# Norms by halves of the tokens around two feed-forward layers, and the gate and up blocks loaded ahead of the modulation's

**Profiler page.** One profiled execution on the slowest core, in us unless ns is written; L12 is line 12 of the kernel. 1 busy time (PEld: TensorE's weight loads), 2 busy tenths in 40 slices (PEclk: granted clock), 3 DMA queues, 4 the chain that ended last, 5 costly groups with the idle time before them and its releaser, 6 DMA issues.

```text
span 2846.2 us, 39295 instructions
## 1 busy us (share of the span) xinstructions
PE 2670.6 (94%) x14668; PEld 2147.4 (75%) x14668; DVE 1271.7 (45%) x1904; ACT 663.0 (23%) x1255; POOL 1335.5 (47%) x862
## 2 busy tenths in 40 slices
PE   7989999989999989889989999999879998899997
PEld 6667777767777768666868888888667876778886
DVE  6941222262222244444354444444666554455545
ACT  2221000031000023566131100000445543211112
POOL 6356555535555554133545444433353311676661
PEclk9999999999999999899989999999999998999998
DMA  5124444434444432000111111121101100223331
GB/s 189 45 82 154 142 147 147 142 115 137 145 144 140 142 117 67 23 1 1 47 43 60 59 59 59 59 66 59 38 30 44 44 29 23 78 93 96 96 95 53
DMA packets 67369, 235.57 MB, mean 83 GB/s; under 512 B 8144, under 2 KB 9552, under 8 KB 67152
## 3 DMA queue, kind: packets, MB, share of 16 engines
q1 hardware_dynamic: 65792, 233.64, 25.5%
q10 hardware_dynamic: 1488, 0.69, 0.1%
HBM read 232.21 MB, written 2.10 MB: 82 GB/s over the span
## 4 chain that ended last, share of the span: by engine, by line
PE 84%; DVE 7%; issue 4%; ACT 2%; POOL 2%; DMA 1%; DVEq 0%; SPq 0%; ACTq 0%; POOLq 0%
PE ps L589 65%; PE ps L1083 2%; PE ps L1055 2%; PE ps L780 2%; PE ps L982 2%; PE ps L744 2%; PE ps L968 1%; PE ps L1105 1%; POOL X L566 1%; PE ps L708 1%; DVE X L1952 1%; DVE Alo L1572 1%; DMA raw<-in_stream 1%; DVE tmp L1565 1%; PE ps L789 1%
## 5 line engine op out<-in xcount | busy, mean ns | idle before, releaser
L460 POOL TENSOR_SCALAR whi<-raw 128x1024 fp32r<-128x1024 f32 x332 | 364.4, 1098 | 1188.6 <-DMA raw<-in_stream 1188.4
L462 POOL TENSOR_TENSOR wlo<-raw,whi 128x1024 fp32r<-128x1024 f32 x332 | 813.7, 2451 | 27.7
L589 PE MATMUL ps<-Ahi,whi 128*128 128x512 f32 (+1 forms) x2128 | 727.5, 373 | 37.4 <-DVE Alo L1572 17.2
L589 PE MATMUL ps<-Alo,whi 128*128 128x512 f32 (+1 forms) x2128 | 719.5, 369 | 0.0
L589 PE MATMUL ps<-Ahi,wlo 128*128 128x512 f32 (+1 forms) x2128 | 719.0, 369 | 0.0
L589 PEld LDWEIGHTS ps<-Ahi,whi 128*128 128x128 f32 x2128 | 375.4, 190 | 129.7 <-issue 22.5
L589 PEld LDWEIGHTS ps<-Ahi,wlo 128*128 128x128 f32 x2128 | 375.0, 190 | 68.2
L589 PEld LDWEIGHTS ps<-Alo,whi 128*128 128x128 f32 x2128 | 375.3, 190 | 66.4 <-issue 0.7
L589 PE MATMUL ps<-hhi,whi 128*128 128x512 f32 x1120 | 376.1, 373 | 19.1 <-DVE X L1952 18.2
L589 PE MATMUL ps<-hhi,wlo 128*128 128x512 f32 x1120 | 372.7, 370 | 0.0
L589 PE MATMUL ps<-hlo,whi 128*128 128x512 f32 x1120 | 370.3, 367 | 0.0
(11 more groups left out here) (267 smaller groups left out, 2839.4 us busy)
## 6 DMA issues: line engine op xcount, KB each, us to landing
raw<-in_stream SPq DMA_DIRECT2D x428, 512.0 KB, 3.8
X<-in_xT SPq DMA_DIRECT2D x2, 1024.0 KB, 6.5
arena<-in_dft SPq DMA_DIRECT2D x1, 2048.0 KB, 16.7
out_xT<-X SPq DMA_DIRECT2D x2, 1024.0 KB, 4.3
X<-in_ctxT SPq DMA_DIRECT2D x1, 1024.0 KB, 19.1
w<-in_stream SPq DMA_DIRECT2D x2, 512.0 KB, 4.3
vec<-in_vec SPq DMA_DIRECT2D x1, 364.5 KB, 7.5
arena<-in_fmap SPq DMA_DIRECT2D x1, 256.0 KB, 12.2
```

What stands on the lines that cost most here:

```text
L460: pool.tensor_scalar(whi[:, s, part], raw[:, s, part], 1.0, 1.0, ALU.mult, ALU.mult).then_inc(sem("w_hi"), 1)
L462: pool.tensor_tensor(wlo[:, s, part], raw[:, s, part], whi[:, s, part], ALU.subtract).then_inc(sem("w_split"), 1)
L589: mm = pe.matmul(dst[c], w[:, b % RING, off:off + P], rhs(k, part, c0, n), start=(k == 0 and w is whi and part == 0), stop=(k == kn - 1 an ...
```

**Old kernel.**

| | before |
|---|---|
| time, median of 3 runs (lowest to highest) | 2850.11 us (2848.12 to 2853.12) |
| the profiled execution: time, span of the core | 2848.06 us, 2846.2 us |
| granted TensorE clock, mean | 0.97 |
| PE busy | 2670.6 us, 94% |
| DVE, ACT, POOL busy | 1271.7 us, 663.0 us, 1335.5 us |
| the chain of waits, by engine | PE 84%, DVE 7%, issue 4%, ACT 2%, POOL 2%, DMA 1% |
| TensorE waiting for `Alo` (L1572, norm before attention) | 17.2 us in 6 waits |
| TensorE waiting for `wlo` (L462) | 10.8 us in 3 waits |
| `raw<-in_stream` | 428 loads of 512 KB, median 3.8 us to landing |

**Task.**

```python
def rmsnorm(x, g):
    inv = lax.rsqrt(jnp.mean(x * x, axis=-1, keepdims=True) + RMS_EPS)
    return x * inv * g

def swiglu_ffn(h, w_gate, w_up, w_down):          # 1024 -> 2816 -> 1024
    return (jax.nn.silu(h @ w_gate) * (h @ w_up)) @ w_down

# first_block, x is 512 tokens x 1024 features, two layers:
#   layer 0 mixes with Fourier and convolution heads, layer 1 with centred pools
    x = x + y                                      # layer 0: y = concat([ya, yb]) @ w_out_ab
    h = rmsnorm(x, norm_ffn_g[layer])
    x = x + swiglu_ffn(h, ffn_w_gate[layer], ffn_w_up[layer], ffn_w_down[layer])
# after layer 1: x = rmsnorm(x, final_g), the input of second_block

# second_block, ctx is 256 tokens x 1024 features, two layers:
    mod_x = jax.nn.silu(c) @ w_ada[i] + b_ada[i]   # six shifts, scales and gates
    mod_c = jax.nn.silu(c_ctx) @ w_ada[i] + b_ada[i]
    hx = x * (1.0 + sc1) + sh1
    hc = ctx * (1.0 + csc1) + csh1
    # layer 0: keys and values of hx and hc (2 heads of 64 each), queries, rotary turns,
    # windowed attention, then the projection; layer 1: differential attention
    x = layer_norm(alpha * x + g1 * ax, ln1_g[i], ln1_b[i])
    fx = sqrelu_mlp(x * (1.0 + sc2) + sh2, mlp_w1[i], mlp_w2[i])
    x = layer_norm(alpha * x + g2 * fx, ln2_g[i], ln2_b[i])
```

**Modification.** The stream order of each feed-forward's first four blocks becomes gate, up, modulation, modulation, and the first feed-forward's first up block `U0` is loaded and split in the arena, over `upad`, `conv` and `pf`. TensorE runs the first gate and up columns before the two modulation blocks. The norm `n2` before the first feed-forward and the norm `n5` before attention run in two halves of 256 tokens, woven into the last matmuls ahead of them (the end of the output projection, the last down block), which also run by halves. The first feed-forward's gate and up columns then run by halves; keys and values run together in three parts of 256 columns (first half, context, second half). `n5`'s residual scaling moves from VectorE to GpSimd. The diff, cut:

```diff
+HALF_T = T // 2
+PART_COLS = {"n2": [(0, HALF_T), (HALF_T, HALF_T)], "n5": [(0, HALF_T), (HALF_T, HALF_T)]}
+LAST_DOWN = (4, 5, 0, 1, 2, 3)
+KV_PARTS = ((0, HALF_T, 0), (T, C, 1), (HALF_T, HALF_T, 0))
...
+U0 = B_FF[0] + 1
+def in_stream(b):
+    for first in B_FF:
+        if 0 <= b - first < 4:
+            return first + (b - first + 2) % 4
+    return b
...
+            sp.wait_ge(*when("z_done", HEADS_A))
+            for half in range(2):
+                part = slice(half * HALF, (half + 1) * HALF)
+                sp.wait_ge(*when("w_split", SPLITS[U0 - RING] + half + 1))
+                sp.dma_start(u0[:, part], ins["stream"][in_stream(U0), :, part]).then_inc(sem(f"raw{U0 % RING}{half}"), 16)
...
-                for b in (B0 + 2, B0 + 3):
-                    split_block(b)
+                for half in range(2):
+                    split(B0 % RING, half, 16 * (B0 // RING) + 16, SPLITS[B0 + (f == 0)] + half + 1)
+                if f:
+                    split_block(B0 + 1)
...
-            split_run(B_KV, ring_end(B_WOA))
+            split_run(B_KV, B_WQA + 2)
+            pool.wait_ge(*when("n5_kept", 1))
+            for i in range(KT):
+                pool.tensor_tensor(X[:, i, 0:T], X[:, i, 0:T], rstd[:, 0:T], ALU.mult).then_inc(sem("n5_x"), 1)
+            split_block(B_WQA + 2)
+            for i in range(KT):
+                pool.wait_ge(*when("n5_x", i + 1))
+                pool.tensor_scalar(X[:, i, 0:T], X[:, i, 0:T], rg[:, 0, i:i + 1], 1.0, ALU.mult, ALU.mult)
+                pool.tensor_scalar(X[:, i, T:TT], X[:, i, T:TT], ALPHA, 1.0, ALU.mult, ALU.mult).then_inc(sem("n5_res"), 1)
+            split_run(B_WQA + 3, ring_end(B_WOA))
...
-            wout(range(8), 6, KT)
+            wout(range(4), 6, KT)
+            wout_half(0, (4, 5))
+            part_sums("n2", 0, range(0, 4))
+            wout_half(0, (6, 7))
+            wout_half(1, (4, 5))
+            part_sums("n2", 0, range(4, 8))
+            wout_half(1, (6, 7))
+            part_back("n2", 0)
+            part_sums("n2", 1, range(0, 4))
...
+                if f == 0:
+                    first_up(name, B0)
+                else:
+                    columns(f"{name}_up", [(SPLITS[b], b) for b in (B0, B0 + 1)], X_ONLY, banks[0:4], ready)
                 for e in range(2):
-                    ada(B0 + e, e)
-                columns(f"{name}_up", [(SPLITS[b], b) for b in (B0 + 2, B0 + 3)], X_ONLY, banks[0:4], ready)
+                    ada(B0 + 2 + e, e)
                 ada_select(name, 1)
...
+            def first_up(name, b):
+                for p, (c0, n) in enumerate(PART_COLS["n2"]):
+                    for k in range(KT):
+                        pe.wait_ge(*when("n2_out", p * KT + k + 1))
...
+                        for j in range(4):
+                            mm = product([ps[:, j, c0:c0 + n]], [(c0, n)], b + j // 2, k * 256 + j % 2 * P, a_rhs, k, KT)
+                            if p == 1 and k == KT - 1 and j % 2 == 0:
+                                mm.then_inc(sem(f"{name}_up"), 1)
+                            if p == 1 and k == 3 and j == 1:
+                                mm.then_inc(sem("w_used"), 1)
+                            if p == 1 and k == KT - 1 and j % 2:
+                                mm.then_inc(sem("w_used"), 1 if j == 1 else 2)
+            def last_down(name, at, slot):
+                pe.wait_ge(*when(f"{name}_h", 2 * FF_IT))
+                for m in range(6):
+                    down_half(name, at, slot, 0, m)
+                part_sums("n5", 0, range(0, 4))
+                for m in (6, 7):
+                    down_half(name, at, slot, 0, m)
+                for m in (0, 1):
+                    down_half(name, at, slot, 1, m)
+                part_sums("n5", 0, range(4, 8))
+                for m in range(2, 6):
+                    down_half(name, at, slot, 1, m)
+                part_back("n5", 0)
+                part_sums("n5", 1, range(0, 4))
+                for m in (6, 7):
+                    down_half(name, at, slot, 1, m)
...
-            norm_squares("n5", X_ONLY)
-            columns("kvA_done", [(SPLITS[B_KV], B_KV)], X_CTX, [[ps[:, 4, :], ps[:, 5, 0:C]], [ps[:, 6, :], ps[:, 7, 0:C]]], "n5_out")
-            for k in range(KT):
-                mm = product([ps[:, 0, :], ps[:, 1, 0:C]], X_CTX, B_KV + 1, k * 256, a_rhs, k, KT)
+            for part, (c0, n, c) in enumerate(KV_PARTS):
+                for k in range(KT):
+                    pe.wait_ge(*when("n5_out", part * KT + k + 1))
...
+                    for j in range(3):
+                        b, off = (B_KV, k * 256 + j * P) if j < 2 else (B_KV + 1, k * 256)
+                        mm = product([ps[:, 2 * j + c, at:at + n]], [(c0, n)], b, off, a_rhs, k, KT)
...
-                    rows(b, 1 if first else 2)
+                    if not first:
+                        rows(b, 2)
...
+                    if first:
+                        rows(b + 2, 1)
...
-            for k in range(KT):
-                dve.tensor_scalar(X[:, k, T:TT], X[:, k, T:TT], ALPHA, None, ALU.mult)
-                dve.scalar_tensor_tensor(out=X[:, k, 0:T], in0=X[:, k, 0:T], scalar=rg[:, 0, k:k + 1], in1=norm_scale("n5", 0, T),
-                                         op0=ALU.mult, op1=ALU.mult).then_inc(sem("n5_res"), 1)
+            for p, (c0, n) in enumerate(PART_COLS["n5"]):
+                mm = dve.tensor_copy(rstd[:, c0:c0 + n], part_scale("n5", p))
+            mm.then_inc(sem("n5_kept"), 1)
```

More of the change, by code:

```diff
@@ L405, in load, with load_run, load_rounds @@
             def load(b, slot, half):
+                at = in_stream(b) if isinstance(b, int) else b
                 sp.dma_start(raw[:, slot, half * HALF:(half + 1) * HALF],
-                             ins["stream"][b, :, half * HALF:(half + 1) * HALF]).then_inc(sem(f"raw{slot}{half}"), 16)
+                             ins["stream"][at, :, half * HALF:(half + 1) * HALF]).then_inc(sem(f"raw{slot}{half}"), 16)
+            def load_run(first, end):
+                for b in range(first, end):
+                    for half in range(2):
+                        sp.wait_ge(*when("w_used", 2 * (b - RING) + half + 1))
+                        load(b, b % RING, half)
+            def load_rounds(first, end):
+                with sp.Fori(first // RING, end // RING) as i:
+                    for s in range(RING):
+                        for half in range(2):
+                            sp.wait_ge(*when("w_used", 2 * RING * i + (2 * (s - RING) + half + 1)))
+                            load(RING * i + s, s, half)
             for h in range(2):
@@ L421, in _ @@
             last = B_WOUT + 3
[L422 to L425, removed]
+            load_run(RING, last)
             sp.wait_ge(*when("y_done", HEADS_A))
@@ L430, in _ @@
                 sp.dma_start(w9[:, part], ins["stream"][last, :, part]).then_inc(sem(f"raw{last % RING}{half}"), 16)
[L431 to L444, removed]
+            sp.wait_ge(*when("z_done", HEADS_A))
+            for half in range(2):
+                part = slice(half * HALF, (half + 1) * HALF)
+                sp.wait_ge(*when("w_split", SPLITS[U0 - RING] + half + 1))
+                sp.dma_start(u0[:, part], ins["stream"][in_stream(U0), :, part]).then_inc(sem(f"raw{U0 % RING}{half}"), 16)
+            load_run(last + 1, U0)
+            own = (U0 + 4 + RING - 1) // RING * RING
+            load_run(U0 + 1, own)
+            again = B_FF[1] // RING * RING
+            load_rounds(own, again)
+            own = (B_FF[1] + 4 + RING - 1) // RING * RING
+            load_run(again, own)
+            load_rounds(own, N_BLOCKS // RING * RING)
+            load_run(N_BLOCKS // RING * RING, N_BLOCKS)
             for h in range(2):
@@ L550, in _ @@
                 pool.tensor_tensor(w9lo[:, part], w9[:, part], w9hi[:, part], ALU.subtract).then_inc(sem("w_split"), 1)
+            pool.wait_ge(*when("conv", 4))
+            for half in range(2):
+                part = slice(half * HALF, (half + 1) * HALF)
+                pool.wait_ge(*when(f"raw{U0 % RING}{half}", 16 * (U0 // RING) + 16))
+                pool.tensor_scalar(u0hi[:, part], u0[:, part], 1.0, 1.0, ALU.mult, ALU.mult).then_inc(sem("w_hi"), 1)
+                pool.wait_ge(*when("w_hi", SPLITS[B_FF[0]] + half + 1))
+                pool.tensor_tensor(u0lo[:, part], u0[:, part], u0hi[:, part], ALU.subtract).then_inc(sem("w_split"), 1)
             band_matrices()
@@ L586, in product @@
                 mm = None
-                for w, part in ((whi, 0), (whi, 1), (wlo, 0)):
+                hi, lo = (u0hi, u0lo) if b == U0 else (whi[:, b % RING, :], wlo[:, b % RING, :])
+                for w, part in ((hi, 0), (hi, 1), (lo, 0)):
                     for c, (c0, n) in enumerate(cols):
-                        mm = pe.matmul(dst[c], w[:, b % RING, off:off + P], rhs(k, part, c0, n),
-                                       start=(k == 0 and w is whi and part == 0), stop=(k == kn - 1 and w is wlo))
```

(179 more changed lines are left out.)

126 lines of the change are left out of this document (95 added, 31 removed).

**After the run.** Run time went up by 0.69%.

The changed kernel takes 2869.51 us (median of 4 runs, 2865.1 to 2870.3), against 2849.11 us for the kernel before (median of 4, 2847.17 to 2853.12): 0.7% slower, ratio 1.0069 with a 95% interval of 1.0056 to 1.0081. The profiled execution took 2870.3 us, its span was 2868.5 us. TensorE's busy time rose by only 11.7 us, from 2670.6, so about half of the 22.3 us by which the span grew is new waiting.

The account below looks back on a forecast made before the run. TensorE is busy for 94% of the span, so time can be won only where it waits. Terms -1 + 2 - 2.5 sum to about -1 us, within noise: 2849 us forecast, range 2840 to 2858.

Parts of the forecast that it names:

- the first feed-forward: First feed-forward, up to its next gate block: earlier columns offset by a longer refill and slow clock, -1 to 0 us.
- the second: Second feed-forward: columns end near 656 instead of 663.14, but refill costs 8 us more and slow clock 1 us: +2 us.
- attention: Key, value and query columns: earlier start against bare rotations; queries start near 1085.5 instead of 1087.97, -2.5 us.
- The refill: Behind both feed-forwards' first columns: next gate block waits for a slot and load, about 10.5 us where it was 2.2.
- What the early start would win: First feed-forward columns run from about 184 to 210; second's start about 633.5 instead of 640.84, ending near 656.
- The restart at the low clock: Gate block after each refill begins at the low clock: about 1.4 us in the first feed-forward, 1 us in the second.
- the bare rotations: Before the query columns: keys and values end together, so rotations and transposes hide behind nothing, about 9 us.
- the halved down block: Last down block before attention, run by halves: 48 x 0.03 = 1.5 us more, with sums and scale hidden behind it.
- The strongest way to slower: Four loads take turns, both refills cost 3 us more, bare rotations eat attention's gain: 2858 us; slower given 0.22.

**Why the prediction was wrong.**

The prediction was no change: 2849 us, 2840 to 2858. It came out 20.4 us slower, 2869.51 against 2849.11 us. The main cause is that work which had hidden behind matmuls was laid bare at three places: the ring of weight slots has to refill behind the first gate and up columns of both feed-forward layers (gaps of 13.1 and 12.3 us, 2.2 us before), and the rotation of the keys has nothing behind it (12.6 us, 3.8 before). With the old block order and with the key columns ahead of the value columns the kernel is level with the one before, 2853.46 us, ratio 1.0007 (0.9989 to 1.0024), though both norms still run by halves; only the stretch up to the first feed-forward's second gate block is still 5.1 us longer there.

Forecast and measured, with the slow clock behind each gap: the first feed-forward -1 to 0 us, and it cost 4.0 + 1.4; the second +2 us, and it cost 6.0 + 1.5; attention -2.5 us, and it cost 7.9. That is 20.8 us in the profiled executions, whose spans differ by 22.3 us.

- **The refill: the mechanism was right, and a term before the load was put at nothing.** The prediction said that the next gate block's load stands behind a modulation block that is used only after the first columns, and put the gap at 10.5 us, where it had been 2.2 us. It was 13.1 and 12.3 us. From the issue of that load to the first matmul it took 11.3 and 10.3 us (215.53 to 226.83, 670.54 to 680.83), about the forecast. What the forecast left out are the 1.8 and 2.0 us from the end of the columns to that issue, in which the modulation matmuls start and the loads ahead are issued one after another, in the second feed-forward some 0.6 us each (669.35, 669.95, 670.54). In the second refill five half blocks, the one waited for last, are issued from 667.24 to 670.54, in the first four from 213.09 to 215.53; the DMA engines moved 315 and 302 GB/s in these gaps, and the load waited for took 7.84 and 7.59 us to land (3.97 us before, ahead of the second feed-forward), and then comes the split. The Trainium skill, "DMA: Bandwidth & Descriptors", section Specifications, gives about 358 GB/s as the limit of one core's HBM reads. The means of the two gaps stay under it, but slices of 1.1 us at the end of the second reach 422 GB/s, so here the measurement goes beyond that figure. That the loads ahead set the gap was shown by using up the gate block first, with the same blocks, widths and matmuls: then the load waited for was issued 0.8 us after the columns, 0.6 us behind one other load, and landed after 5.09 us; the second feed-forward's gap fell to 9.6 us, and the kernel to 2861.64 us.
- **What the early start would win was overrated.** The first feed-forward's columns were to start at 184 and end at 210; they ran from 186.5 to 213.8. The last matmul of the output projection started at 181.84, so the end of the norm's first half stood bare behind it, and the columns took 27.2 us instead of 26, at a granted clock of 0.89. The second feed-forward's columns were to end 7 us earlier; from the end of the pool's matmuls they ended 4.1 us earlier (668.57 - 634.84 = 33.7 us, 37.8 before). They started 8.9 us behind the pool, near the forecast 8.2, but took 24.8 us. The forecast let all 96 matmuls take some 22.5 us, by a row of 22.30 us that counts 90: in the kernel before, six had run ahead of the wait (from 634.52 on, the last of them below). The granted clock of the columns was 0.92, and is now 0.88.

```profile
635.78 0.39 PE L589 MATMUL ps<-Ahi,wlo 128*128 128x512 f32 x1
```

- **The restart at the low clock** was forecast at 1.4 and 1 us; it cost 1.4 and 1.5 us, as the 48 matmuls of the gate block took 12.55 and 12.58 us instead of 11.1. The granted clock was 0.72 and 0.70 in the gaps, in which TensorE was busy for less than half the time, and 0.89 in the stretch behind them; it had been 1.00 in both before. Right behind the gap matmuls of 512 columns follow each other after 0.43 us (227.42 to 227.85), later after 0.23 us (230.15 to 230.38): the lower and the higher of the clock's two levels, 1.2 and 2.4 GHz. The Trainium skill, "TensorE: Matmul & The Clock Gate", section What's actually happening, says that the engine's clock is gated to 1.2 GHz when it has idled and released to 2.4 GHz by activity; the trace agrees.
- **Halves or order.** In the first feed-forward the prediction let the early start of the halves pay for the refill. The runs say that either part alone spoils it: from the output projection to the second gate block it is 90.8 us before, 94.8 us changed, 95.2 us with the new order at full width, and 95.8 us with the halves in the old order (26 us of half-width columns behind a late load). So what was lost there is not won back by the old order alone. What the two would cost separately in other surroundings stays open; each figure is from one execution, and the same code varied from 93.3 to 94.8 us there.
- **Attention was forecast at -2.5 us and cost +7.9 us.** The step that failed is that the columns of keys and values would end about 7.5 us early, and that the bare rotations would take 9 us. The columns started 5 us early instead of 9 (1068.78 less 17.15 us of earlier loss, against 1056.49): the halved last down block reached its second half before that was split, and the norm's first tiles came late. They took 31.6 us instead of 28, and so ended only 1.0 us early; from their end to the queries it took 12.6 us, where it was 3.8 before. That the two ends coming together is the cause was shown by running the key columns first: the stretch from the last down block but one to the queries fell from 78.4 to 71.7 us (70.5 before), the kernel from 2869.51 to 2861.45 us. The halved down block, the norm by halves and the residual scaling moved to GpSimd were not tested alone; with the key columns first this stretch is 1.2 us longer than before, and what each adds or saves in it stays open.

The strongest way to slower that the prediction named, loads that take turns and bare rotations, is what happened, but at 11.5 us more than its 2858 us.

**What to carry to other kernels.**

Moving needed blocks to the front of a ring moves the wait behind them: count, for the first block after them, which slot it lands in, when that slot is given back, how many loads are released with it, and how long their issue takes. Before two products are woven into one loop, ask which of them has the longer tail of work behind it, and let that one end first. A gain in start time is only worth what is left after the next thing that waits, and a new gap is paid twice, with its length and with the slower clock behind it.

**What the runs showed of the hardware.**

A half-width (256-column) matmul of a split product follows its neighbour after 0.12 us (1066.73 to 1066.85 us in the changed kernel), so two take 0.24 us, where one of 512 columns takes 0.23 us (230.15 to 230.38): halving the width costs little in matmul time here. The prediction priced such a matmul at 0.13 us, the pace of the pool's matmuls, and so the halved down block at 1.5 us; by the pace measured here it costs about 0.2 us more than the 11.30 us at full width (an estimate from 96 times 0.12 us).

A start after waiting costs more than the halving: the second feed-forward's 96 full-width columns took 24.82 us at a granted clock of 0.88, 2.6 us more than twice the 11.11 us of 48 at full clock.

A load of a half block (512 KB) landed after 3.97 us ahead of the second feed-forward in the kernel before, after 5.09 us with one load just ahead of it, and after 7.59 and 7.84 us as the last of four and five released together.
